# A conditioned encoder layer on one core: reordered modulation rows, small products spread among w_out's, and w_in parts split in another order

**Profile.** One profiled execution on the slowest core, in us unless ns is written; L12 is line 12 of the kernel. 1 busy time (PEld: TensorE's weight loads), 2 busy tenths in 40 slices (PEclk: granted clock), 3 DMA queues, 4 the chain that ended last, 5 costly groups with the idle time before them and its releaser, 6 DMA issues.

```text
span 1156.5 us, 16653 instructions
## 1 busy us (share of the span) xinstructions
PE 1029.0 (89%) x6369; PEld 392.4 (34%) x6370; DVE 399.1 (35%) x678; ACT 187.8 (16%) x308; POOL 10.3 (1%) x14
## 2 busy tenths in 40 slices
PE   5999999999899989888888889999988888888886
PEld 2877647433223222222222223333222222222222
DVE  0775475623323222222222222322322222222225
ACT  2685113400111000000000000100000000000002
POOL 0010000000000000000000000000000000000000
PEclk9999998999999989999999999999999999999999
DMA  9996586799999999999999998999999999999994
GB/s 373 390 337 246 206 319 242 296 405 421 429 428 429 427 431 429 428 429 431 428 431 429 429 430 359 402 426 430 428 430 429 430 429 430 428 431 429 431 427 198
DMA packets 43601, 456.12 MB, mean 394 GB/s; under 512 B 4598, under 2 KB 5594, under 8 KB 15898
## 3 DMA queue, kind: packets, MB, share of 16 engines
q1 hardware_dynamic: 41664, 453.13, 93.7%
q10 hardware_dynamic: 1914, 2.67, 0.7%
HBM read 454.73 MB, written 1.05 MB: 394 GB/s over the span
## 4 chain that ended last, share of the span: by engine, by line
DMA 45%; PE 44%; DVE 5%; ACT 3%; issue 2%; ACTq 0%; SPq 0%; DVEq 0%
DMA pairs<-in_w_gu 44%; PE ps L785 17%; PE ps L813 7%; PE ps L768 7%; PE ps L642 2%; PE ps L532 1%; PE ps L534 1%; PE ps L533 1%; DVE area L1494 1%; DMA ring<-in_ada_w 1%; PE ps L614 1%; DVE area L1491 1%; PE ps L479 1%; DVE area L1488 1%; PE ps L798 1%
## 5 line engine op out<-in xcount | busy, mean ns | idle before, releaser
L785 PE MATMUL ps<-pairs,area 128*32 128x512 f32 x3200 | 388.2, 621 | 70.9 <-DMA pairs<-in_w_gu 70.7
L1514 DVE TENSOR_TENSOR merged<-merged,ps 128x2048 f32<-128x2048 f32 x33 | 75.5, 2288 | 567.7 <-PE ps L768 567.7
L785 PEld LDWEIGHTS ps<-pairs,area 128*32 128x32 f32 x3200 | 93.5, 108 | 354.2 <-issue 293.5
L813 PE MATMUL ps<-pairs,areas 128*64 128x512 f32 x544 | 120.5, 595 | 4.8 <-ACT areas L1113 4.8
L1109 ACT ACTIVATE area<-area 128x512 f32<-128x512 f32 x33 | 20.8, 630 | 535.5 <-DVE area L1488 535.5
L768 PE MATMUL ps<-ye,areas 64*128 64x512 f32 x272 | 79.0, 706 | 0.7 <-ACT ye L1117 0.7
L727 PE MATMUL ps<-x_sb,area 128*64 128x512 f32 x272 | 65.9, 605 | 1.1 <-DVE area L1463 0.3
L813 PEld LDWEIGHTS ps<-pairs,areas 128*64 128x64 f32 x544 | 38.7, 137 | 74.8 <-issue 74.0
L813 PE MATMUL ps<-areas 128*64 128x512 f32 x256 | 58.5, 598 | 4.5 <-ACT areas L1113 4.5
L1117 ACT ACTIVATE ye<-ps 128x512 f32<-128x512 f32 x33 | 19.7, 597 | 239.4 <-PE ps L813 239.4
L813 PE MATMUL ps<-hv,areas 128*64 128x512 f32 x256 | 57.7, 592 | 0.0
(11 more groups left out here) (243 smaller groups left out, 805.1 us busy)
## 6 DMA issues: line engine op xcount, KB each, us to landing
pairs<-in_w_gu SPq DMA_DIRECT2D x128, 2048.0 KB, 23.3
pairs<-in_w_dn SPq DMA_DIRECT2D x32, 2048.0 KB, 29.9
areas<-in_w_dn SPq DMA_DIRECT2D x16, 2048.0 KB, 28.0
hv<-in_w_dn SPq DMA_DIRECT2D x16, 2048.0 KB, 32.3
ring<-in_ada_w SPq DMA_DIRECT2D x24, 1024.0 KB, 7.7
ring<-in_w_in SPq DMA_DIRECT2D x14, 1024.0 KB, 11.2
ring<-in_w_out SPq DMA_DIRECT2D x4, 1024.0 KB, 8.5
ring<-in_w_br_pool SPq DMA_DIRECT2D x3, 1024.0 KB, 5.0
```

The lines of the kernel that those rows point to most:

```text
L785: last = mm(hidden(q, c), xg[:, kk % 4, rows_at:rows_at + PART], both(unit, q), start=False, stop=(kk == GU_UNITS - 1), skip_group_check=True)
L813: last = mm(ps[CAP * h:CAP * h + CAP, DOWN, :], lhs, unit[:, r * D + h * BANK:r * D + (h + 1) * BANK], start=(u == 0 and r == 0), stop=(u ...
L1514: V.tensor_tensor(yacc[:, :, :], yacc[:, :, :], ps[:, TURN:8, :].rearrange("p (t h) n -> p t (h n)", t=TT), ALU.add)\
```

**Timings so far.**

- median of 3 runs: 1156.82 us (1155.74 to 1160.29)
- profiled execution: 1158.2 us, span 1156.5 us
- TensorE matmul busy: 1029.0 us, 89%
- VectorE busy: 399.1 us, 35%
- ScalarE busy: 187.8 us, 16%
- DMA: 456.12 MB, mean 394 GB/s
- chain that ended last: DMA 45%, TensorE 44%, VectorE 5%, ScalarE 3%, issue 2%

**Task.**

```python
def hybrid_mixer(h, w_in, pool_w, pool_b, pool_scale, w_br_attn, w_br_pool, w_out):
    p = h @ w_in
    q, k, v, u, g = jnp.split(p, [SB_WIDTH, 2 * SB_WIDTH, 3 * SB_WIDTH, 3 * SB_WIDTH + POOL_WIDTH], axis=-1)
    ...
    g_attn, g_pool = jnp.split(jax.nn.sigmoid(g), N_BRANCHES, axis=-1)
    merged = g_attn * (attn @ w_br_attn) + g_pool * (pool @ w_br_pool)
    return merged @ w_out

def reference(x, c, ...):
    c_act = jax.nn.silu(c)
    for l in range(DEPTH):
        mod = (c_act @ ada_w[l] + ada_b[l])[:, None, :]
        shift1, scale1, gate1, shift2, scale2, gate2 = jnp.split(mod, 6, axis=-1)
        h = rmsnorm(x, pre1_g[l]) * (1.0 + scale1) + shift1
        y = hybrid_mixer(h, w_in[l], pool_w[l], pool_b[l], pool_scale[l], w_br_attn[l], w_br_pool[l], w_out[l])
        x = x + gate1 * rmsnorm(y, post1_g[l])
        h = rmsnorm(x, pre2_g[l]) * (1.0 + scale2) + shift2
        y = moe(h, router_w[l], router_b[l], w_gu[l], b_gu[l], w_dn[l], b_dn[l])
        x = x + gate2 * rmsnorm(y, post2_g[l])
    return x
```

**Modification.** The copies of the second and third modulation rows out of PSUM become three copies each (`deal`), which write 64 of the 128 rows with even and odd channels already apart, so that each turn is one plain product for all columns. The turns of the last third and the router constant are issued one by one between the groups of three products of w_out's last four parts. In w_in, ScalarE casts part 16 ahead of the Ln of the attention stage instead of behind it, and VectorE makes the low parts 16 and 17 ahead of the two attention operations that wait for that Ln. VectorE makes the low part 35 before it copies the router constant.

```diff
--- before.py
+++ after.py
@@ -289,6 +289,17 @@
             elif u >= 0:
                 used(engine, *MIX_UNITS[u])
 
+        MODROWS = (1, 4, 7)
+
+        def deal(copy, rows_at, bank):
+
+            done = s["modrow_ready"]
+            copy(modrow[64 - rows_at:128 - rows_at, :], ps[64 - rows_at:128 - rows_at, bank, :]).then_inc(done, 1)
+            for u in range(2):
+                own = slice(256 * u, 256 * u + 256)
+                copy(modrow[rows_at:rows_at + 64, own].rearrange("q (i p) -> q i p", i=2),
+                     ps[rows_at:rows_at + 64, bank, own].rearrange("q (p i) -> q i p", i=2)).then_inc(done, 1)
+
         def in_block_done(engine, n, t):
             if t == 0:
                 engine.wait_ge(s["in_done"], n)
@@ -419,7 +430,7 @@
                     pe.wait_ge(lo_ready, p + 1)
                     yield p % 2, w_hi[:, p % PAIRS, :], w_lo[:, p % PAIRS, :]
 
-            def project_split(name, i, bank, n_k):
+            def project_split(name, i, bank, n_k, between=None):
 
 
                 for half, whi, wlo in parts_of(name, i):
@@ -432,7 +443,10 @@
                         last = mm(o, act_lo[:, kk, at], whi[:, ws], start=False, stop=(kk == n_k - 1))
                         if kk == n_k - 1 and (t, h) != (1, 1):
                             last.then_inc(s["y_done"], 1)
-                    last.then_inc(pair_used, 1)
+                        if (t, h) == (1, 1):
+                            last.then_inc(pair_used, 1)
+                        if between is not None:
+                            between(4 * half + 2 * t + h)
 
             def in_pairs(two, i):
 
@@ -458,18 +472,16 @@
                               ada_sum[j][:, q * BANK:(q + 1) * BANK], start=True, stop=True)
                 last.then_inc(s["ada_done"], 1)
 
+            def ada_col(j, i, bank):
+
+                view = ps[:, bank, 0:16].rearrange("p (q i) -> p i q", i=4)
+                return mm(view[:, i, :], modrow[:, i * P:(i + 1) * P], k("quad"), start=True, stop=True)
+
             def ada_cols(j, bank):
 
-                pe.wait_ge(s["modrow_ready"], j + 1)
-                view = ps[:, bank, 0:16].rearrange("p (q i) -> p i q", i=4)
-                dealt = {0: (), 1: (2, 4), 2: (0, 2)}[j]
+                pe.wait_ge(s["modrow_ready"], MODROWS[j])
                 for i in range(4):
-                    if dealt:
-                        a, b = dealt
-                        mm(view[:, i, a:b], in_pairs(modrow[:, 256 * (i // 2):256 * (i // 2 + 1)], i % 2),
-                           k("quad")[:, a:b], start=True, stop=True)
-                    a, b = {0: (0, 4), 1: (0, 2), 2: (2, 4)}[j]
-                    last = mm(view[:, i, a:b], modrow[:, i * P:(i + 1) * P], k("quad")[:, a:b], start=True, stop=True)
+                    last = ada_col(j, i, bank)
                 last.then_inc(s["modcol_done"], 1)
 
             def keep_busy(products, bank):
@@ -666,18 +678,38 @@
             ada_summed(2, 6)
             pe.wait_ge(act_lo_ready, 7)
             spread_over(1, 4)
-            project_split("w_out", 2, 0, DB)
+
+            def router_constant(kk):
+
+                return mm(ps[:, 4, 0:EXPERTS], diag[:, kk, :], rw_sb[:, kk, :], start=(kk == 0), stop=False,
+                          skip_group_check=True)
+
+            def in_third(n):
+
+                if n == 0:
+                    pe.wait_ge(s["modrow_ready"], MODROWS[2])
+                if n < 4:
+                    last = ada_col(2, n, 7)
+                    if n == 3:
+                        last.then_inc(s["modcol_done"], 1)
+                    return
+                if n == 4:
+                    pe.wait_ge(s["spread_ready"], 1)
+                    pe.wait_ge(s["shift_ready"], 1)
+                    pe.wait_ge(router_in, 32)
+                router_constant(n - 4)
+
+            def in_fourth(n):
+
+                if n < 4:
+                    router_constant(4 + n)
+                elif n == 4:
+                    mm(ps[:, 4, 0:EXPERTS], ones[0:1, :], rb_sb[0:1, :], start=False, stop=True, skip_group_check=True)\
+                        .then_inc(s["logit0_done"], 1)
+
+            project_split("w_out", 2, 0, DB, in_third)
             pe.wait_ge(act_lo_ready, 8)
-            ada_cols(2, 7)
-            pe.wait_ge(s["spread_ready"], 1)
-
-            pe.wait_ge(s["shift_ready"], 1)
-            pe.wait_ge(router_in, 32)
-            for kk in range(DB):
-                mm(ps[:, 4, 0:EXPERTS], diag[:, kk, :], rw_sb[:, kk, :], start=(kk == 0), stop=False)
-            mm(ps[:, 4, 0:EXPERTS], ones[0:1, :], rb_sb[0:1, :], start=False, stop=True)\
-                .then_inc(s["logit0_done"], 1)
-            project_split("w_out", 3, 0, DB)
+            project_split("w_out", 3, 0, DB, in_fourth)
             spread_over(2, 6)
 
             quarters = [(t, h) for t in range(TT) for h in range(2)]
@@ -1019,7 +1051,7 @@
             steps[0] += 2
             act.wait_ge(s["act_step"], steps[0])
             for p, func, scale, bias in ((14, ACT.Exp, -1.0, 0.0), (15, ACT.Ln, 1.0, 1.0)):
-                split_hi(p)
+                split_hi(*((14,) if p == 14 else (15, 16)))
                 link(A(area2[:, 1536:3072], area2[:, 1536:3072], func, scale=scale, bias=bias))
             A(stat[:, 13:14], stat[:, 0:1], ACT.Copy).then_inc(s["sp_part"], 1)
 
@@ -1030,7 +1062,7 @@
                     A(gates[:, t, (n - 3) * BANK:(n - 2) * BANK], ps[:, 2 * ((n - 1) % 2) + t, :], ACT.Sigmoid)\
                         .then_inc(s["gates_ready"], 1)
 
-            split_hi(16, 17)
+            split_hi(17)
             gate_block(3)
             split_hi(18, 19, 20, 21)
             gate_block(4)
@@ -1056,7 +1088,7 @@
                     .then_inc(act_hi_ready, 1)
             split_hi(31, 32, 33)
             act.wait_ge(s["ada_done"], 2)
-            A(modrow[:, :], ps[:, 6, :], ACT.Copy).then_inc(s["modrow_ready"], 1)
+            deal(nc.scalar.copy, 0, 6)
             act.wait_ge(s["spread_done"], 1)
             A(spread[:, :].rearrange("p (h n) -> p h n", h=2), ps[:, 4:6, :], ACT.Copy).then_inc(s["spread_ready"], 1)
             split_hi(34, 35)
@@ -1207,7 +1239,10 @@
                     used(dve, "ada0", DB - 1)
                 else:
                     dve.wait_ge(s["ada_done"], 1)
-                V.tensor_copy(modrow[:, :], ps[:, bank, :]).then_inc(s["modrow_ready"], 1)
+                if j == 0:
+                    V.tensor_copy(modrow[:, :], ps[:, bank, :]).then_inc(s["modrow_ready"], 1)
+                else:
+                    deal(V.tensor_copy, 64, bank)
 
             def mod_cols(j, bank):
                 dve.wait_ge(s["modcol_done"], j + 1)
@@ -1282,8 +1317,9 @@
             bias_rest(1)
             split_lo(*range(11, 14))
             ada(2)
-            split_lo(14, 15)
+            split_lo(14, 15, 16)
             ada(3)
+            split_lo(17)
 
             z0, z1 = ps[:, 4:6, :], ps[:, 6:8, 0:SEQ]
             dve.wait_ge(s["sp_part"], 1)
@@ -1293,7 +1329,7 @@
             V.scalar_tensor_tensor(out=area2[:, 1024:1536].rearrange("p (a n) -> p a n", a=2), in0=z1, scalar=0.0,
                                    in1=e1.rearrange("p (a n) -> p a n", a=2), op0=ALU.max, op1=ALU.add)\
                 .then_inc(s["sp_ready"], 1)
-            split_lo(*range(16, 20))
+            split_lo(18, 19)
             ada(4)
             split_lo(20, 21)
             ada(5)
@@ -1358,10 +1394,9 @@
             mod_cols(2, 7)
             link(factor(2, 4 * DB, "pre2_g", 1.0))
             link(factor(3, 5 * DB, "post2_g", 0.0))
-            split_lo(34)
+            split_lo(34, 35)
             dve.wait_ge(s["logit0_done"], 1)
             V.tensor_copy(logit0[:, :], ps[:, 4, 0:EXPERTS]).then_inc(s["logit0_ready"], 1)
-            split_lo(35)
             dve.wait_ge(s["logit0_ready"], 1)
             link(V.tensor_tensor(rw_sb[:, :, :], rw_sb[:, :, :], over(fac[:, 2, :], EXPERTS), ALU.mult))
             diagonal(3)
```

**Predicted.** TensorE was taken to set the pace up to the first expert, with a transfer-bound rest that moves along. w_in 3.7, turns 0.9 and w_out net 3.4 sum to 8.0 us: 1148.8 us, range 1146.3 to 1153.5.

**Effect.** New time over old: 0.9948, so faster.

| | before | changed |
|---|---|---|
| median of 12 runs each | 1157.65 us (1154.58 to 1165.23) | 1152.88 us (1150.20 to 1154.91) |
| ratio, 95% interval | | 0.9948 (0.9927 to 0.9968) |
| profiled execution, span | 1156.5 us | 1150.6 us |

The medians differ by 4.8 us, and the ratio makes it 6.0 us (3.7 to 8.5). The forecast of 1148.8 us, 8.0 us of gain, had the direction and, roughly, the places. The measured median lies near the slow end of its range of 1146.3 to 1153.5 us, and none of the 12 runs came down to 1148.8 us.

The account below looks back on a forecast made before the run.

Parts of the forecast that it names:

- That time saved ahead of the experts moves the whole rest: Before the first reload of gate-and-up weights (228.13): time saved there should move the whole transfer-bound rest.
- the doubt that expert loads absorb a part of a gain: Expert stage: the gain could fall short of 8.0 us if expert loads absorb a part; no size given.
- w_in, 3.7 us forecast: In w_in: the 2.34 us wait for a low part and 1.4 us of halved clock behind it go, gain 3.7 us.
- part 18's low part would be ready just when needed: In w_in: part 18 should be ready at 87.1, just as TensorE needs it.
- The turns, 0.9 us at each place: Turns of the second and third modulation rows: both sets go from 16 to 8 products, saving 0.9 us at each place.
- w_out, 4.4 to 4.8 us forecast up to y: In w_out: spread small products keep the clock; with the turns 4.4 us to y's first quarter, perhaps 4.8 with the router row.
- The late router result, 1.3 us forecast: VectorE before y: it must first take the later router result, scale weights and build the diagonal, delaying y some 1.3 us.
- The sum, 8.0 us forecast: Whole kernel: 3.7 for w_in, 0.9 for the turns and 3.4 for w_out net make 8.0 us, a time of 1148.8 us.
- w_out's net: In w_out: the gain up to y less VectorE's delay of some 1.3 us, net 3.4 us.
- The strongest way to the other side: In w_out: inserted products halve the clock earlier for some 24 products, 4.8 us, and w_in's gap moves on; near 1158 us.
- New idle time of TensorE before the turns of x: Ahead of the x turns: TensorE's new idle time could drop the clock for the routing stage; no size given.

**Why the prediction was nearly right, and where it was not.**

The main cause, with its number: TensorE reaches the first expert 6.95 us sooner (217.31 for 224.26), and everything behind it is driven from there. Counted from a point ahead of all edits, the start of the weights' part 15 in w_in (a part is half a 1 MB slot; ScalarE casts its high part and VectorE subtracts its low part, and TensorE needs both), it is 7.16 us. On the same count w_in's new order alone gave 3.18 us and the plain turns of the modulation rows alone 4.84 us: they shorten a run of 34 small products to 26, and in that trace the stretch of half clock behind the run was gone. With both and the small products in one lump it was 6.62 us, since there the clock fell again for eight large products. Spreading the small products as well made it 7.16 us, 0.54 us more. In the times this is not to be seen: the ratio was 0.9948 (0.9927 to 0.9968) for the whole change, 0.9945 (0.9926 to 0.9965) with nothing spread, and 0.9940 (0.9913 to 0.9968) with the plain turns alone. Intervals this wide, about 2 to 3 us to either side, do not say which of the three is fastest; the order of the parts rests on the traces.

**That time saved ahead of the experts moves the whole rest.** Right. The first reload of expert weights moved by the same 6.95 us, and the last gate-and-up weights landed 7.2 us sooner. With 23 idle products put in ahead of the experts the reload came 19.8 us and the end 20.6 us later, so the doubt that expert loads absorb a part of a gain did not come true. The weight transfers bound the expert stage, yet they cannot use the time before it, since their buffers are still in use: in the change their share was 0.56 from 211.8 to 217.3 and 0.20 from 217.3 to 222.8.

**w_in, 3.7 us forecast, 3.2 measured.** From the start of part 15 to the end of w_in's fourth block of columns TensorE took 14.70 us for 17.93. The wait of 2.34 us for the low part of part 16 and the half clock behind it went as foreseen. The step that failed is that part 18's low part would be ready just when needed. Moving the attention inputs 2.7 us later moved GpSimd's causal masking onto that low part: VectorE took 1.90 us for it and not 1.22, and TensorE waited. With the masking held back it took 1.2 us, the wait was gone, and the stretch was 13.99 us. The forecast weighed whether the late inputs left enough slack for those who wait for them, but not what they would then run beside. The kernel before could have told: there the same masking ran beside three low parts, and they took 4.79 us instead of 1.2 each.

**The turns, 0.9 us at each place.** Right for the second third: from the end of w_in's fourth block to the sum of the last modulation third TensorE took 87.56 us for 88.47, 0.91 less. At w_out the term was too small, because the turns do more than save themselves. Alone they brought the first square of y from 19.05 us after the sum of the last third to 14.99: 4.06 us, where the 0.9 of their own time is only the first part. The rest is the clock, 1.00 in the 5.5 us behind the small products where the kernel before had 0.51, and router products at 0.113 us apiece (1.81 for sixteen) for 0.145.

**w_out, 4.4 to 4.8 us forecast up to y, 4.38 measured.** The size was right, the reason half wrong, and the sum partly lucky: its named terms, 2.4 for the clock, 0.4 for the router products and 0.9 for the turns, add up to 3.7 us and not to 4.4; with the router's bias row, which took 0.56 us on the chain before and now comes behind the first square, they make 4.3. The forecast gave the kept clock to the spreading. In the changed kernel the clock does hold, but with the small products left in a lump it held as well in one trace (w_in's order as before), and in another (w_in's new order) it fell for eight large products, 1.6 us. With 26 small products for 34 the fall was shorter in the one and gone in the other; why the two differ stays open.

**The late router result, 1.3 us forecast, 1.36 measured.** Right. VectorE had 3.88 us of idle time ahead of y and had none afterwards: it scaled the router weights and built the diagonal (0.42 and 1.22 us) while y was already there. With the router constant finished two places sooner that hold-up was 1.34 us smaller. This is what took the worth out of the spreading. Against the lump behind which the clock fell it gained 1.91 us up to y and kept 0.56 us at x1, and against the lump behind which the clock held it gained 0.32 us up to y and lost 1.03 us at x1.

**The sum, 8.0 us forecast; 7.16 at the first expert counted from part 15, 6.0 (3.7 to 8.5) by the ratio of times.** About 0.5 of the missing 0.8 us is w_in, through the low part of part 18. The rest is w_out's net, which was taken at 3.4 and was 3.02; by the forecast's own bounds of 4.4 to 4.8 less 1.3 it could be 3.1 to 3.5.

**The end of the kernel, at which the forecast put nothing.** In the profiled execution another 1.1 us went in the expert stage: from the first reload to the down products of the last expert it took 910.34 us for 909.21. The last eight scatter products took 3.71 us for 2.44, at half clock while the last weights landed. This comes and goes from trace to trace: the same stretch took 911.52 us with w_in's order alone, 910.53 with both edits and nothing spread, 910.46 with the router constant sooner, 911.97 with the 23 idle products, 908.51 with the plain turns alone and 909.61 with the masking held back. In the last two the granted clock stayed at 1.00 ahead of the down products, and the end won back 0.7 us in the first of them. None of these kernels differs in its expert stage, so the few microseconds there are no part of what the edits are worth; whether an edit upstream makes the fall more likely is open.

**The strongest way to the other side**, the inserted products thinning w_out until the clock halves earlier, did not occur: the granted clock was 1.00 from 184 to 200, with an inserted pair behind every third large product.

**New idle time of TensorE before the turns of x, the forecast's other doubt,** grew from 0.83 to 1.62 us. In the change it cost no clock. But in the two other kernels whose VectorE was held up as long, the one with the masking held back and the one with 23 idle products more, the clock fell behind the same wait, to 0.73 and 0.59, and to 0.75 and 0.56, over 5 us of the routing; the first lost 0.52 us by it. In the five kernels that waited only 0.83 us it stayed at 1.00 there. So the change escaped this loss by luck in its profiled execution, and in others it may pay it; how often, no run shows.

**What to carry to other kernels.**

Small products can cost more than their own time when they come in a run, since the large products behind them can run at half clock; the first remedy is to have fewer of them, and that needs no interleaving. Before spreading an off-path result among the main products, look at who consumes it: if the same engine must next take the main result, the late arrival is paid there. And when an edit moves an off-path step, check the steps that it will now run beside, not only its slack.

**What the runs showed of the hardware.**

**GpSimd and VectorE waited for each other.** In w_in, VectorE makes low parts of the weights by subtracting, while GpSimd applies the causal mask. The low part of part 18 (two inputs in SBUF) was issued at 86.03 while GpSimd's first select ran from 85.78 to 86.85; it ended at 87.93, which is 1.1 us after GpSimd's end, its time alone being 1.2, as it was with the masking held back. GpSimd's second select, 0.64 us when alone, began at 86.80 and ended at 88.42, 0.5 us after VectorE's. The times fit each waiting for the whole of the other's instruction. The Trainium skill says so ("SBUF — State Buffer", section "Who interferes with whom"): a VectorE instruction with two SBUF inputs contends with a GpSimd instruction that reads SBUF, and the shared ports are an exclusive lock. By that rule the trace agrees to 0.15 us.

**The same small products do not always halve the clock.** 26 small products in 3.05 us were followed by large ones at a granted clock of 0.60 (4.3 us, eight at 0.43 us), and in another kernel, at another time, 26 in 3.07 us by large ones at 1.00. The first expert's products began at 0.70 in one kernel and at 1.00 in another, after the same work in the same 5.5 us. Ahead of the last expert's down products the clock was 0.50 for some 6 us in the change and 1.00 with the plain turns alone. Behind the same wait of 1.6 us ahead of the turns of x it stayed at 1.00 in one kernel and fell to 0.73 and 0.59 in another. 0.43 and 0.23 us for 512 columns are the two levels, 1.2 and 2.4 GHz. The Trainium skill ("TensorE: Matmul & The Clock Gate", section "What's actually happening") says that the count of slow products at a kernel's start varies from run to run; here the fall in the middle of a kernel varied too. A gain of a microsecond upstream can be given back this way, as the 1.57 us with the router constant sooner.
